# Two one-column buffers allocated later in SBUF, and a work area 13 columns smaller

## The diff under test

SBUF tensors are placed one behind the other in the order in which they are allocated, each at a multiple of 32 bytes of the partition. `eps` and `scratch`, 4 bytes each, stood between `h_low` and `w_high`; they now stand behind `cmask_bf`. So `w_high`, `w_low`, `ring`, `cst`, `zeros_bf`, `ident_bf`, `mask_bf`, `pick_bf` and `cmask_bf` start 64 bytes earlier: `w_high` at byte 49280 of the partition where it was at 49344. From `rstd` on the addresses are as before. The work area is 13 columns (52 bytes) shorter; float32r tensors that are allocated behind it in a stage (`fox_out`, `blocks`, `levels`, `lora`) start 32 bytes earlier. The instructions are the same.

```diff
         h_hi, h_lo = sb("h_high", [P, DC, S], F32R), sb("h_low", [P, DC, S], F32R)
-        eps, scratch = sb("eps", [P, 1]), sb("scratch", [P, 1])
         w_hi, w_lo = sb("w_high", [P, NSLOT, SLOT], F32R), sb("w_low", [P, NSLOT, SLOT], F32R)
         ring = sb("ring", [P, NSLOT, SLOT])
...
         pick_bf, cmask_bf = sb("pick_bf", [P, FOX_H], BF16), sb("cmask_bf", [P, TT * CMP], BF16)
+        eps, scratch = sb("eps", [P, 1]), sb("scratch", [P, 1])
         rstd, rstd_half, rstd_in = [sb(n, [P, TT]) for n in ("rstd", "rstd_half", "rstd_inner")]
...
-        WORK = 23 * 1024 - 131 - S - DC * FOX_H - FOX_H - DC - 2 * TT - 1 - 4 * DC
+        WORK = 23 * 1024 - 144 - S - DC * FOX_H - FOX_H - DC - 2 * TT - 1 - 4 * DC
```

## The program it belongs to

```python
def fox_mixer(h, w_in, b_f, w_out):
    proj = h @ w_in                      # [256,1024] @ [1024,4112]
    ...
    return (o * jax.nn.silu(z)) @ w_out

def _conv_ffn(h, w_up, conv_w, conv_b, w_down):
    u = h @ w_up                         # [256,1024] @ [1024,5632]
    ...
    gate, up = jnp.split(y, 2, axis=-1)
    return (jax.nn.silu(gate) * up) @ w_down

def reference(x, ...):
    x = first_block(x, ...)              # FOX, NSA, each with x + rmsnorm, and a last rmsnorm
    return second_block(x, ...)          # HGRN2, FFN, MLA, FFN
```

## The kernel as it stood

| | |
|---|---|
| time, median of 3 runs | 1019.09 us (1013.5 to 1021.83) |
| the profiled execution: its time, its span | 1021.83 us, 1020.0 us |
| TensorE matmul busy | 986.8 us (97%), 8176 matmuls |
| TensorE weight load busy | 938.1 us (92%) |
| VectorE busy | 767.8 us (75%) |
| ScalarE busy | 549.8 us (54%) |
| GpSimd busy | 65.8 us (6%) |
| main DMA queue | 152.01 MB, 49.9% of 16 engines' span |
| granted TensorE clock, mean | 0.996 |

### Its profile

The page is one execution under the profiler, slowest core; times in us unless marked ns, Lnnn a source line. Parts: engine busy times, 40 slices in busy tenths (PEclk is TensorE's granted clock), DMA queues, the critical chain, the costliest instruction groups (busy, mean ns, idle before and its releaser), DMA issues. The chain is left out here.

```text
span 1020.0 us, 20361 instructions
## 1 busy us (share of the span) xinstructions
PE 986.8 (97%) x8176; PEld 938.1 (92%) x8178; DVE 767.8 (75%) x1300; ACT 549.8 (54%) x869; POOL 65.8 (6%) x54
## 2 busy tenths in 40 slices
PE   7999999999999999999999999999999999999997
PEld 5999999897778999899999999999998899999996
DVE  5766776867787678598657978788876759888885
ACT  5545555364766656543555545454765556545541
POOL 4000004000000400000030000000000430000000
PEclk9999999999999999999999999999999999999999
DMA  8544435893112557400455766665531347765741
GB/s 281 173 130 147 137 126 150 246 287 99 63 43 84 165 172 215 152 1 16 151 166 145 216 176 195 175 201 170 151 124 42 85 124 206 207 206 170 217 149 42
DMA packets 184141, 153.08 MB, mean 150 GB/s; under 512 B 12477, under 2 KB 176900, under 8 KB 184068
## 3 DMA queue, kind: packets, MB, share of 16 engines
q1 hardware_dynamic: 183858, 152.01, 49.9%
q10 hardware_dynamic: 210, 0.05, 0.0%
HBM read 148.91 MB, written 1.05 MB: 147 GB/s over the span
## 5 line engine op out<-in xcount | busy, mean ns | idle before, releaser
L447 PE MATMUL bank<-h_high,w_high 128*128 128x256 f32 x1312 | 373.2, 284 | 8.3 <-DVE ffn_normed L1096 3.4
L448 PE MATMUL bank<-h_low,w_high 128*128 128x256 f32 x1312 | 365.7, 279 | 0.0
L449 PE MATMUL bank<-h_high,w_low 128*128 128x256 f32 x1312 | 365.6, 279 | 0.0
L399 ACT ACTIVATE w_high<-ring 128x2048 fp32r<-128x2048 f32 x137 | 261.7, 1913 | 136.8 <-PE bank L449 130.4
L409 DVE TENSOR_TENSOR w_low<-ring,w_high 128x2048 fp32r<-128x2048 f32 x118 | 271.4, 2301 | 26.9 <-ACT w_high L399 26.6
L447 PEld LDWEIGHTS bank<-h_high,w_high 128*128 128x128 f32 x1312 | 247.4, 189 | 11.2 <-issue 6.4
L448 PEld LDWEIGHTS bank<-h_low,w_high 128*128 128x128 f32 x1312 | 248.9, 190 | 0.5 <-issue 0.5
L449 PEld LDWEIGHTS bank<-h_high,w_low 128*128 128x128 f32 x1312 | 247.4, 189 | 0.0
L447 PE MATMUL bank<-ffn_hidden_high,w_high 128*128 (+1 forms) x352 | 98.2, 279 | 2.8 <-DVE ffn_hidden_low L1129 2.8
L448 PE MATMUL bank<-ffn_hidden_low,w_high 128*128 (+1 forms) x352 | 98.0, 279 | 0.0
L449 PE MATMUL bank<-ffn_hidden_high,w_low 128*128 (+1 forms) x352 | 98.0, 279 | 0.0
(11 more groups left out here) (352 smaller groups left out, 1735.1 us busy)
## 6 DMA issues: line engine op xcount, KB each, us to landing
ring<-in_ffn_w_up_dram SPq DMA_DIRECT2D x44, 1024.0 KB, 6.0
ring<-in_ffn_w_down_dram SPq DMA_DIRECT2D x22, 1024.0 KB, 5.0
ring<-in_fox_w_in_dram SPq DMA_DIRECT2D x16, 1024.0 KB, 5.9
ring<-in_hgrn_w_in_dram SPq DMA_DIRECT2D x16, 1024.0 KB, 5.6
ring<-in_nsa_w_in_dram SPq DMA_DIRECT2D x14, 1024.0 KB, 5.5
ring<-in_fox_w_out_dram SPq DMA_DIRECT2D x4, 1024.0 KB, 5.0
ring<-in_nsa_w_out_dram SPq DMA_DIRECT2D x4, 1024.0 KB, 5.0
ring<-in_hgrn_w_out_dram SPq DMA_DIRECT2D x4, 1024.0 KB, 5.0
```

Source lines behind the costliest of these rows:

```text
L399: i = nc.scalar.activation(dst, src, ACT.Copy)
L447: nc.tensor.matmul(o, ah, bh, start=start, stop=False, **kw)
L448: nc.tensor.matmul(o, ah, bl, start=False, stop=False, **kw)
L449: return nc.tensor.matmul(o, al, bh, start=False, stop=stop, **kw)
```

## Measured

Change in run time: +2.6%.

The kernel after takes 1045.14 us (median, 1043.44 to 1046.04), the kernel before 1019.99 us (1013.5 to 1021.83): a ratio of 1.0256, 95% interval 1.0208 to 1.0305. The change made the kernel 25 us slower.

A forecast was written before the change was run, and what follows sets the result against it. The prediction took TensorE to bound the kernel, with matmuls covering 987 of 1020 us. Its terms summed to 0 us, give or take 8 us of scatter; it forecast 1018 us, 8 times in 10 between 1009 and 1024 us.

The forecast's parts named there:

- TensorE bounds the kernel: Whole kernel: matmuls cover 987 of 1020 us; the largest group of products sat idle only 8.3 us.
- ScalarE's slack: ScalarE's rounding pass waits 130 us for TensorE to free a slot, so it runs ahead of need.
- VectorE and ScalarE are indifferent to the shift: VectorE's subtraction (2301 ns) and ScalarE's pass (1913 ns) are off the path; a few per cent would vanish in slack.
- The rows show no address cost: TensorE's products: weights take 279 ns as moving or stationary operand, so moved addresses were taken to cost nothing.
- the sum: Whole kernel: 0 us of change, give or take the 8 us scatter between runs.
- two groups at one pair of addresses: hgrn_out and mla_out, both at the start of the work area, against w_low: 276 and 280 ns.
- scatter of the moment: The 1.4% between hgrn_out's 276 and mla_out's 280 ns was put down to the moment, not the address.
- The way to slower: Reads of fox_out, blocks and lora, shifted 32 bytes, cost 10% more: some 6 us, 1025 us; slower by over 1%: 0.06.
- The range: Whole kernel: 8 times in 10 between 1009 and 1024 us; within 1% with chance 0.83.
- the scatter of before: Differences between the three runs of the kernel before: 8 us.
- a cost of 4 ns on all products: Way to faster: some 6500 products each regain 4 ns, 26 us, giving 993 us; faster by over 1%: 0.11.

## Afterwards

### Why the prediction was wrong

The forecast was 1018 us, no change; the kernel took 1045.14 us, ratio 1.0256 (1.0208 to 1.0305).

The main cause is the position of each product's two operands, the weights and the activations, to each other. By the 64 bytes that the two small buffers took up, the weights had stood 64 bytes off the activations modulo 128, in every product. Without them both operands of most products start at the same position modulo 128 bytes, and TensorE starts most matmuls every 120.0 ns instead of every 113.3 or 117.7. Over 6504 matmuls the mean went from 115.4 to 119.7 ns, 28 us; TensorE's busy time rose by 28.6 us. With the move alone the kernel took 1045.0 us. With the weights left in place and h moved beside them by 64 it took 1034.25, and there products of h came every 120.0 ns and those of ffn_hidden, still 64 apart from the weights, every 113.8. With everything moved by 64, so that the weights stood where the slow kernel has them but the difference was kept, it took 1022.44 against 1022.23 of the kernel before. It is the difference of the two addresses that costs, not either address. Which two reads of TensorE get in each other's way was not shown.

Point by point:

- That TensorE bounds the kernel held: its busy time carried the whole loss to the end. ScalarE's slack held too (its waits for TensorE grew from 130 to 156 us).
- That VectorE and ScalarE are indifferent to the shift held: 2301 and 1913 ns became 2300 and 1912.
- "The rows show no address cost" is the step that failed: the sum put the price of the moved addresses at 0 us, and it was 4.3 ns on the mean of 6504 matmuls, 28 us. The rows compared the weights as moving and as stationary operand (279 ns each), and two groups at one pair of addresses (276 and 280 ns). But in every one of these rows the weights stood at 64 and the activations at 0 modulo 128. Rows that all hold one difference cannot show what the difference costs. That two values occur at one pair of addresses shows that something else counts too; I read it as proof that addresses don't count.
- The same reading hid a second error: 276 and 280 ns were taken as scatter of the moment. They are two levels of the distance between starts, 113.3 and 117.7 ns, each held over whole tiles at a granted clock of 1.00.
- The way to slower was looked for in the shift by 32 bytes of fox_out, blocks and lora, the activations that stand behind the work area, some 6 us. With the smaller work area alone, which makes this shift, there was no measurable difference: 1022.66 against 1022.23 us, ratio 0.9994 (0.9958 to 1.003).
- The range was built on the scatter of before, 8 us, and no theory in it reached 1045; a cost of 4 ns on all products was named, 26 us, but only as something that the change might give back.

The Trainium skill, page "TensorE: Matmul & The Clock Gate", section "Step-by-step: what each phase is for", says of TensorE's two read ports: "Loading the next tile's weights doesn't steal SBUF read bandwidth from the running matmul." By that rule the move would have changed nothing. The measurement decides against it for operands at the same position modulo 128: between 400 and 434 us, with h stationary and at its old address, the median load of h_low went from 188 to 192 ns and that of the matmul that streams w_high from 280 to 283 ns, when of these two operands only the weights had moved.

### What to carry to other kernels

In a kernel that TensorE bounds, look up where the stationary and the moving operand start modulo 128 bytes: a few bytes of another buffer between two large ones can be the pad that keeps them apart, and tidying it away cost 2.5% here, with float32r products of 128x128 by 128x256; other types and shapes were not tried. Read the distance between starts over a whole tile, not the duration of a matmul: steps of 4 ns on a row are worth 28 us when 6504 matmuls pay them. And when rows are to show that a property doesn't matter, make sure that they differ in it.

### What the runs showed of the hardware

- Three steady distances between starts of the same 128x128x256 float32r matmul, at a granted clock of 1.00: 113.3, 117.7 and 120.0 ns. With the operands 64 bytes apart the first two occur, with both at the same position the third (94% of the products when all stood so, nearly all others at 118 to 119). With only one of the two weight buffers at the activations' position most products stand at 117 to 119 ns; with `w_low` there and `w_high` 64 bytes off, 12% of them average 121 to 122, by a second distance of 127. The Trainium skill, page "TensorE: Matmul & The Clock Gate", section "Back-to-back issue gap", gives N / 2.4 + 2.5 ns for single matmuls apart from their loads, by estimate 109 ns at 256 columns; no steady distance of these products is that short.
- With the operands 64 bytes apart, which of the two levels a stretch falls into is not fixed by addresses: the second feed-forward layer ran at 113.3 ns in the profile of before and at 117.8 in that of the kernel with the smaller work area, where the weights, h and ffn_hidden stand at the same addresses. This goes with the wide spread of such kernels (1016.35 to 1028.99 us in 19 runs of before; 25% of products at 113 ns in a profiled run of 1026.76 us, 53% in one of 1021.83), while in the kernel after 86% of the products are at one distance and its five executions lie between 1043.44 and 1047.28. What picks the level was not tried.
- A difference of 32 bytes gave no one distance. As moving operand, fox_out and blocks against the weights took a mean of 118.3 ns in the kernel after, where they start 32 bytes below the weights modulo 128, and 117.3 with the smaller work area alone, where they start 32 above, without a steady distance from start to start. As stationary operand blocks took 116.9 ns in the first and 119.9 in the second (96 matmuls each).
- Operands that agree modulo 128 need not agree modulo 512 to be slow: with eps and scratch moved and the work area left as it was, fox_out starts 163584 bytes behind w_high, 639 times 256, and its products come every 120.0 ns like those of h, which agrees with the weights modulo 512. Whether the positions repeat every 128 or every 256 bytes was not tried: operands that agree modulo 128 agree modulo 256 in all of these kernels.
